# The prompt's query tiles in the sparse attention, taken from the first to the last

## The chip, the core and the metric

One core of one Trainium2 chip runs the program. It has a matmul engine (TensorE, PE in the profile, PEld for its weight loads), VectorE (DVE), ScalarE (ACT), GpSimd (POOL), SyncE (SP, which here only issues transfers), and 16 DMA engines that move data between device memory and the on-chip memory. The metric is the device time of one execution in microseconds (us). TensorE's clock has two levels, 2.4 and 1.2 GHz; the profile's granted clock of a stretch is 1.00 at the first and 0.50 at the second.

## The reference

Two layers of a decoder trunk, for a prompt group (512 tokens of one sequence) and a sample group (8 sequences of 4 new tokens with 2048 past ones), which share the weights. A layer is a SwiGLU block, a mixer and a second SwiGLU block, each followed by a layer norm. The mixer has three parts; the one that matters here is an attention with 8 query heads over 2 key heads of 64 channels, in three branches (compressed blocks, selected blocks, sliding window), each with its own keys and values:

```python
def _mixer_prompt(h, P):
    ...
    o_c, o_s = _cmp_slc_prompt(q, keys)
    o_w = _window_prompt(q, kw_, vw_)
    o_nsa = _gate_merge(gates, o_c, o_s, o_w)
    o_gm = _gmlp(gu, gv, ws, gb)
    ...
    o_pool = _pool(z_ext, 0, pw, ps)
    y = jnp.concatenate([o_nsa, o_gm, o_pool], -1) @ w_o
```

For the prompt the selection takes every block, since there are only 8 of them and 16 may be taken, so both the selected and the window branch are causal attention over all earlier tokens: a query tile of 128 tokens attends to 1, 2, 3 or 4 key blocks of 128. For the sample group the same three branches run over paged caches of 2048 past tokens, with a real choice of 16 among 33 blocks, which needs a ranking.

## The kernel before

Each engine has its own program, written out by hand, and semaphores tie them together. Per layer they run the first SwiGLU block, the input projection, the rotary embedding and the turning of rows into columns, the prompt's compressed branch (`prompt_compressed`), the stage that the change touches (`prompt_attention`), then gating and pooling, the output projection and the second SwiGLU block.

`prompt_attention` exists once for each of PE, ScalarE and VectorE. It runs over 64 units, u = 0 to 63: the query tile t is the outermost index, then the head group g (4), the branch (selected or window), and the key head. Two units with neighbouring u make a pair w = u // 2; buffers alternate by u or w. A pair passes through these steps:

- PE, `pair_scores(w)`: the scores of 128 queries against (t + 1) x 128 keys for both key heads, and the triangle mask, two small matmuls with `TRI`. It waits until ScalarE has read the scores of the pair before.
- VectorE, `maxima(u)` at L2092: the row maxima, read from the score bank.
- ScalarE: the exponential into one of four buffers `pbufs` (three in `WO`, one in `H`), with the row sum beside it.
- VectorE, `weights(u)` at L2099 and L2102: reciprocal of the row sum, then scaling by it and by the gate.
- PE, `turn(u)` at L1042: t + 1 transposes of 128 x 128. ScalarE copies them out (`turned`).
- PE, `times_v(w)`: 2 (t + 1) products with the values; VectorE adds the finished sum of both branches to the output rows in `pj` (`take(i)`, once in two pairs).

The tile of a unit comes from one function, `tile_of`, and in `take` from an expression of its own. Before the change both give t = 3 for the first 16 units (four key blocks, 512 columns) and t = 0 for the last 16 (one key block, 128 columns).

Into this loop the attention of the sample group is threaded: a table `AT` gives a unit number for each of its pieces, and each engine runs its part of a piece when its loop reaches that u. The positions:

```python
AT = dict(keys_1=0, cmp_scores=1, cmp_softmax=2, cmp_weights=4, cmp_turn=5, cmp_columns=6, cmp_outputs=7, cmp_take=8,
          importance=9, rank_ties=10, rank=11, spread_selection=13, mask=14, keys_2=4, keys_3=10, win_scores=17,
          win_rows=18, win_exp=19, win_turn=21, win_columns=22, win_values=26, win_take=27, slc_rows_0=20, slc_exp_0=21,
          slc_rows_1=22, slc_exp_1=23, slc_turn_0=27, slc_values_0=34, slc_values_1=39, slc_turn_1=41,
          slc_values_2=48, slc_values_3=55, slc_take=56, turn_outputs=58, take_outputs=59)
```

The pieces named `keys_n` are scores against half of the paged keys `slc_k` of four sequences, `win_scores` and `win_values` work on the window's keys and values, and `slc_values_0` to `slc_values_3` on the paged values `slc_v`, in the same halves. All these operands pass through one buffer of two halves, `CR` (inside `M` in the profile). A half is loaded only when PE has given it back (`cr_freed`, counted in the order keys, window, values), and a page of 64 KB is one DMA, 32 of them for a half, of which SP issues 16 and POOL 16, one after the other.

Of the kernel before, what the change touches and what calls it, by code (L numbers as in the profile page):

```python
# [40 lines left out]
NT = TP // P  # L41
# [54 lines left out]
def at(l, per_layer, n):  # L96

    return l * per_layer + n
# [6 lines left out]

def tile_of(u):

    return NT - 1 - u // 16


def step(l, steps, name):
# [4 lines left out]
def build(nc, x_in, wi, wo, cmp_t, slc_k, slc_v, win_k, win_v, win_rows, hist_rows, table, par, consts, tri,  # L116
# [4 lines left out]
    with ctx:  # L121
# [396 lines left out]
        def _(pe):  # L518
# [501 lines left out]
            def prompt_attention(l, pieces):  # L1020
                def unit(u):
                    return tile_of(u), u // 4 % 4, u // 2 % 2, u % 2
# [185 lines left out]
        def _(act):  # L1208
# [278 lines left out]
            def prompt_attention(l, pieces):  # L1487
                def turned(u):
                    t, w = tile_of(u), u // 2
                    n = (t + 1) * P  # L1490
                    act.wait_ge(pt_ready, at(l, 64, u + 1))
                    if w >= 2:
                        act.wait_ge(pv_done, at(l, 32, w - 1))
                    af(ptbuf[:, w % 2, 0:t + 1, u % 2 * P:(u % 2 + 1) * P],
                       PS[:, 2 + u % 2, 0:n].rearrange("p (c n) -> p c n", n=P), ACT.Copy).then_inc(ptc_ready, 1)

                for u in range(64 + 3):
                    if u >= 3:
                        turned(u - 3)
                    if u < 64:  # L1500
                        n = (tile_of(u) + 1) * P
                        act.wait_ge(nm_ready, at(l, 64, u + 1))
                        if u >= 4:
                            act.wait_ge(pt_ready, at(l, 64, u - 3))
                        af(pbufs[u % 4][:, 0:n], PS[:, u % 2, 0:n], ACT.Exp, bias=nmx[:, u:u + 1],
                           accum_out=den[:, u:u + 1]).then_inc(p_ready, 1)
                    if u in pieces:
                        pieces[u]()
# [59 lines left out]
        def _(dve):  # L1568
            V = nc.vector

            def settle():

                dve.drain()  # L1573

            def tt(out, a, b, op):
                return V.tensor_tensor(out, a, b, op)  # L1576
# [511 lines left out]
            def prompt_attention(l, pieces):  # L2088
                def maxima(u):
                    n = (tile_of(u) + 1) * P  # L2090
                    dve.wait_ge(sc_ready, at(l, 64, u + 1))
                    V.tensor_reduce(nmx[:, u:u + 1], PS[:, u % 2, 0:n], X, ALU.max, negate=True).then_inc(nm_ready, 1)  # L2092

                def weights(u):

                    t, g, br, kv = tile_of(u), u // 4 % 4, u // 2 % 2, u % 2
                    n = (t + 1) * P
                    dve.wait_ge(p_ready, at(l, 64, u + 1))
                    V.reciprocal(w8[:, u % 2:u % 2 + 1], den[:, u:u + 1])  # L2099
                    settle()  # L2100
                    gt = C_GT + 3 * (4 * kv + g) + br + 1
                    V.tensor_scalar(pbufs[u % 4][:, 0:n], pbufs[u % 4][:, 0:n], w8[:, u % 2:u % 2 + 1],  # L2102
                                    pj[:, t, gt:gt + 1], ALU.mult, ALU.mult).then_inc(weighted, 1)

                def take(i):

                    t, g = NT - 1 - i // 4, i % 4
                    dve.wait_ge(pv_done, at(l, 32, 2 * i + 2))
                    o = pj[:, t, g * P:(g + 1) * P]
                    tt(o, o, PS[:, 4, 0:P], ALU.add)  # L2110
                    dve.drain().then_inc(o_freed, 1)

                for u in range(64 + 4):
                    if 2 <= u <= 64 and u % 2 == 0:
                        weights(u - 2)
                        weights(u - 1)
                    if u < 64 and u % 2 == 0:
                        maxima(u)
                        maxima(u + 1)
                    if u >= 7 and (u - 7) % 4 == 0:  # L2120
                        take((u - 7) // 4)
                    if u in pieces:
                        pieces[u]()
# [237 lines left out]
```

## Time and profile before

| | us |
|---|---|
| median of 3 runs | 2740.72 |
| lowest, highest | 2735.7, 2741.63 |
| the profiled execution | 2744.07 |
| its span in the trace | 2742.3 |
| PE busy | 2564.1 (94%) |
| DVE busy | 1024.1 (37%) |
| ACT busy | 700.2 (26%) |
| POOL busy | 326.4 (12%) |

The span is the time from the first to the last recorded instruction of one profiled execution. Busy shares are averages over stages with different limits: in the large matmul stages PE has hardly a gap, while in the attention stages, whose rows follow further down, three engines take turns. An idle time in brackets behind a row is what the engine waited just before that instruction, and what ended it.

### The profile page before, as it was taken

What the parts mean: (1) busy time and instruction counts of PE and PEld (TensorE: products, weight loads), DVE (VectorE), ACT (ScalarE), POOL (GpSimd) and SP (SyncE); (2) the same over time, 40 slices, a digit from 0 to 9 for tenths busy, and PEclk for the clock granted to TensorE, in tenths of its full rate; (3) what the DMA queues carried; (4) which work ended last, traced back from release to release, by engine and by line L of the source; (5) the groups of instructions that cost most, each with busy time, mean ns of one, the idle gap of its engine ahead of it and who ended that gap; (6) DMA issues with size and microseconds to landing.
All of it is one profiled execution on the core that took longest, in us unless ns stands there. A gap on an engine that the chain in (4) does not pass through costs nothing.

```text
span 2742.3 us, 47362 instructions
## 1 busy us (share of the span) xinstructions
PE 2564.1 (94%) x17900; PEld 2320.5 (85%) x17900; DVE 1024.1 (37%) x1888; ACT 700.2 (26%) x1107; POOL 326.4 (12%) x323
## 2 busy tenths in 40 slices
PE   8999999998887899999999999999988878999997
PEld 8999888797455889999999997888964558999997
DVE  2222121526564552233442221116356636422424
ACT  3121010322352342223332211004124523321312
POOL 0000000033232200002100000000342312000031
PEclk9999999997786899999999999999978869999999
DMA  4322343122522112231223224331134312122222
GB/s 154 128 83 92 119 136 123 43 85 87 186 75 81 59 65 93 78 117 64 99 87 119 92 84 139 127 104 64 64 120 158 91 59 77 62 92 84 95 85 75
DMA packets 110028, 263.75 MB, mean 96 GB/s; under 512 B 15379, under 2 KB 85170, under 8 KB 91314
## 3 DMA queue, kind: packets, MB, share of 16 engines
q1 hardware_dynamic: 99810, 231.12, 24.6%
q0 software_dynamic: 10080, 30.73, 3.5%
q8 instruction: 94, 1.54, 0.2%
q14 instruction: 44, 0.36, 0.0%
HBM read 256.06 MB, written 14.24 MB: 99 GB/s over the span
## 4 chain that ended last, share of the span: by engine, by line
PE 79%; DVE 7%; issue 5%; SPq 3%; ACT 2%; POOLq 1%; PEld 1%; DVEq 1%; DMA 1%; POOL 0%; PEldq 0%; ACTq 0%
PE PS L520 77%; PEld PS L520 1%; SPq L335 1%; DVEq L1573 1%; POOLq L448 1%; DVE x L1728 1%; DVE xs L1718 1%; SPq L346 1%; DVE Z L1576 1%; SPq L331 1%; PE PS L1042 1%; DVE x L1576 0%; DVE Z L1923 0%; DVE Z L1724 0%; POOLq L452 0%
## 5 line engine op out<-in xcount | busy, mean ns | idle before, releaser
L520 PE MATMUL PS<-xs,wi_hi 128*128 128x272 f32 x5376 | 1012.0, 288 | 2.5 <-DVE wi_lo L1576 2.5
L520 PE MATMUL PS<-xs,wi_lo 128*128 128x272 f32 x2944 | 854.9, 290 | 0.0
L520 PEld LDWEIGHTS PS<-xs,wi_hi 128*128 128x128 f32 x5376 | 843.7, 188 | 2.9 <-issue 2.9
L520 PEld LDWEIGHTS PS<-xs,wi_lo 128*128 128x128 f32 x2944 | 559.4, 190 | 0.0
L1576 DVE TENSOR_TENSOR wi_lo<-WI,wi_hi 128x2048 fp32r<-128x2048 f32 x80 | 183.4, 2292 | 402.4 <-ACT wi_hi L1210 402.4
L520 PE MATMUL PS<-H,WO 128*128 128x272 f32 x1408 | 327.5, 394 | 1.5
L520 PEld LDWEIGHTS PS<-H,WO 128*128 128x128 f32 x1408 | 266.1, 190 | 60.9 <-issue 7.0
L1210 ACT ACTIVATE wi_hi<-WI 128x2048 fp32r<-128x2048 f32 x80 | 153.3, 1916 | 319.2 <-DMA WI<-wi_dram 319.2
L439 POOL TENSOR_TENSOR wo_lo<-WO,wo_hi 128x2816 fp32r<-128x2816 f32 x20 | 125.8, 6288 | 805.0 <-ACT wo_hi L1210 805.0
L520 PE MATMUL PS<-wo_hi,xs 128*128 128x352 f32 x768 | 194.1, 330 | 13.6 <-DVE xs L1718 8.3
L520 PE MATMUL PS<-h_hi,wo_lo 128*128 128x272 f32 x704 | 202.7, 288 | 0.0
L520 PE MATMUL PS<-h_hi,wo_hi 128*128 128x272 f32 x704 | 202.5, 288 | 0.0
L520 PE MATMUL PS<-h_lo,wo_hi 128*128 128x272 f32 x704 | 201.7, 287 | 0.0
L1599 DVE SCALAR_TENSOR_TENSOR H<-Z,PS 128x544 f32 (+1 forms) x88 | 63.5, 721 | 333.0 <-ACT Z L1210 333.0
L1645 DVE SCALAR_TENSOR_TENSOR x<-x,PS 128x544 f32 (+1 forms) x38 | 27.4, 722 | 401.9 <-PE PS L520 399.8
L1210 ACT ACTIVATE Z<-PS 128x544 f32<-128x544 f32 (+1 forms) x92 | 57.2, 625 | 461.2 <-PE PS L520 461.2
L520 PE MATMUL PS<-M,WI 128*128 128x256 f32 (+1 forms) x1024 | 141.6, 357 | 17.9 <-DMA M<-slc_v_dram 14.5
L520 PEld LDWEIGHTS PS<-wo_hi,xs 128*128 128x128 f32 x768 | 137.7, 191 | 19.9 <-DVE xs L1718 10.9
L520 PEld LDWEIGHTS PS<-M,WI 128*128 128x128 f32 (+1 forms) x1024 | 118.2, 164 | 34.7 <-issue 15.1
L1210 ACT ACTIVATE Z<-x 128x544 f32 (+2 forms) x58 | 33.6, 579 | 441.1 <-DVEq L1648 386.8
L520 PEld LDWEIGHTS PS<-h_lo,wo_hi 128*128 128x128 f32 x704 | 132.7, 188 | 0.1
L520 PEld LDWEIGHTS PS<-h_hi,wo_hi 128*128 128x128 f32 x704 | 132.4, 188 | 0.1
(220 smaller groups left out, 3014.6 us busy)
## 6 DMA issues: line engine op xcount, KB each, us to landing
WI<-wi_dram SPq DMA_DIRECT2D x94, 1024.0 KB, 4.7
WO<-wo_dram SPq DMA_DIRECT2D x42, 1408.0 KB, 6.0
M<-cmp_t_dram SPq DMA_DIRECT2D x256, 128.0 KB, 2.3
M<-slc_k_dram SPq DMA_DIRECT2D x128, 64.0 KB, 2.2
M<-slc_k_dram POOLq DMA_DIRECT2D x128, 64.0 KB, 2.3
M<-slc_v_dram SPq DMA_DIRECT2D x128, 64.0 KB, 2.1
M<-slc_v_dram POOLq DMA_DIRECT2D x128, 64.0 KB, 2.3
o_win_s_dram<-win_rows_dram POOLq DMA_DIRECT2D x2, 4064.0 KB, 3.8
```

The costliest lines, as they stand in the source:

```text
L331: pages = nc.values_load_multi_w_load_instructions(pt_sb[0:1, ds(first + LOT * g, LOT)], engines=[mybir.EngineType.SP], min_val=0, max_val ...
L335: sp.dma_start(CR[:, p, ds((LOT * g + j) * width, width)], src[ds(l * NPHYS + page, 1), :, :].rearrange("o p n -> p (o n)")).then_inc(cr_f ...
L346: sp.dma_start(CR[:, h, ds((LOT * j + n) * P, P)], src[ds(l * NPHYS + page, 1), :, :].rearrange("o p n -> p (o n)")).then_inc(cr_full[h], 16)
L439: nc.gpsimd.tensor_tensor(wo_lo[:, p, :], WO[:, p, :], wo_hi[p][:, :].bitcast(F32), ALU.subtract).then_inc(wo_split, 1)
L448: pages = nc.values_load_multi_w_load_instructions(pt_sb[0:1, ds(4 * NPG * a + NPG * j + LOT * h, LOT)], engines=[mybir.EngineType.Pool], ...
L520: return nc.tensor.matmul(out, lhsT, rhs, start=start, stop=stop, skip_group_check=True)
L1042: last = nc.tensor.transpose(PS[:, 2 + u % 2, c * P:(c + 1) * P], pbufs[u % 4][:, c * P:(c + 1) * P], ident)
L1210: return nc.scalar.activation(out, in_, func, **kw)
L1573: dve.drain()
L1576: return V.tensor_tensor(out, a, b, op)
L1599: V.scalar_tensor_tensor(h[:, ds(2 * i + p, 1), :].rearrange("p o (a t) -> p (o a) t", a=2), sil[:, p, :, :], 0.5, PS[:, 4 * p + 2:4 * p + ...
L1718: V.scalar_tensor_tensor(xs[:, 1, k, sl], x[:, k, sl], lnp[:, s, 1, k:k + 1], xs[:, 0, k, sl].bitcast(F32), ALU.add, ALU.subtract).then_in ...
```

## The change

Two expressions change. The first 16 units now belong to the first query tile, which has one key block, and the last 16 to the last tile, which has four. The positions of the sample group's pieces, the buffers, the semaphores and the number of steps stay as they are.

```diff
 def tile_of(u):
 
-    return NT - 1 - u // 16
+    return u // 16
...
                 def take(i):
 
-                    t, g = NT - 1 - i // 4, i % 4
+                    t, g = i // 4, i % 4
                     dve.wait_ge(pv_done, at(l, 32, 2 * i + 2))
```

On PE the stage begins as follows. In a row, `PS<-M 128x512` are the prompt's scores (128 queries by 512 keys) and `M,Qblk` the sample group's scores (32x512 is a piece `keys_n`, 32x127 the compressed ones). Rows with - are of before, rows with + of the change.

```order
-L520 MATMUL PS<-M 128x512 x2
+L520 MATMUL PS<-M 128x128 x2
 L520 MATMUL PS<-TRI 128x128 x2
 L520 MATMUL PS<-M,Qblk 32x512 x8
 L520 MATMUL PS<-M,Qblk 32x127 x8
```

The prompt's scores shrink to a quarter, and the sample group's two pieces stand where they stood.

Near the end of the stage on PE, around the last value piece `slc_values_3` (`M,WI 32x128 x32`), with L1042 the transposes and `WO,H` the products with the values, before the change:

```order
L1042 MATMUL PS<-C,WO 128x128
L520 MATMUL PS<-WO,H 64x128 x2
L1042 MATMUL PS<-C,WO 128x128
L520 MATMUL PS<-M,WI 32x128 x32
L520 MATMUL PS<-M 128x128 x2
```

The same place on PE with the change:

```order
L1042 MATMUL PS<-C,WO 128x128 x4
L520 MATMUL PS<-WO,H 64x128 x8
L1042 MATMUL PS<-C,WO 128x128 x4
L520 MATMUL PS<-M,WI 32x128 x32
L520 MATMUL PS<-M 128x512 x2
```

The piece keeps its place between the same steps; each step around it has four times the transposes, products and score columns.

On VectorE in the first quarter, at the end of the ranking of the sample group's blocks (the rows with 64x30), before the change:

```order
L1988 TENSOR_REDUCE Z<-Z 64x30
L1990 TENSOR_SCALAR Z<-Z 64x30
L2099 RECIPROCAL sm<-sm 128x1
L2102 TENSOR_SCALAR WO<-WO,sm,H 128x512
L2099 RECIPROCAL sm<-sm 128x1
L2102 TENSOR_SCALAR H<-H,sm 128x512
```

The same place on VectorE with the change:

```order
L1988 TENSOR_REDUCE Z<-Z 64x30
L1990 TENSOR_SCALAR Z<-Z 64x30
L2099 RECIPROCAL sm<-sm 128x1
L2102 TENSOR_SCALAR WO<-WO,sm,H 128x128
L2099 RECIPROCAL sm<-sm 128x1
L2102 TENSOR_SCALAR H<-H,sm 128x128
```

The ranking is unchanged, and the scalings of the units behind it are a quarter as wide.

## Rows read from the trace of the kernel before

**Rows 1.** Busy time by stretch: from:to, length, PE, PEld, DVE, ACT, POOL, clock, DMA, GB/s.

```profile
709.52:755.34 45.82, 36.79 (x299) 19.96 (x299) 30.42 (x72) 22.38 (x56) 8.59 (x16) 0.89 0.47 154
755.34:804.12 48.78, 39.90 (x323) 25.59 (x323) 32.09 (x72) 24.62 (x63) 12.42 (x24) 0.79 0.22 60
804.12:830.67 26.55, 23.55 (x300) 15.59 (x300) 16.25 (x52) 15.66 (x55) 12.91 (x24) 1.00 0.43 122
830.67:867.81 37.14, 24.95 (x248) 15.82 (x248) 14.66 (x63) 10.36 (x51) 9.24 (x18) 0.70 0.24 65
867.81:902.89 35.08, 31.83 (x146) 25.00 (x146) 11.42 (x29) 8.54 (x16) 4.50 (x1) 0.50 0.16 60
2062.08:2113.01 50.93, 41.25 (x299) 22.57 (x299) 29.71 (x70) 22.43 (x55) 11.38 (x21) 0.81 0.56 181
2113.01:2162.20 49.19, 39.05 (x323) 24.95 (x322) 32.56 (x73) 24.78 (x63) 12.38 (x24) 0.83 0.21 61
2162.20:2188.74 26.54, 23.57 (x301) 15.61 (x301) 16.18 (x52) 15.67 (x55) 12.73 (x24) 1.00 0.43 122
2188.74:2224.94 36.20, 21.84 (x248) 14.10 (x248) 14.60 (x63) 10.35 (x51) 9.43 (x18) 0.76 0.22 65
```

**Rows 2.** Timeline of PE, layer 0, first score matmuls: start, us, operation, idle before.

```profile
751.11 0.69 PE L520 MATMUL PS<-M 64*128 64x512 f32 x1
...
755.34 0.92 PE L520 MATMUL PS<-M 64*128 64x384 f32 x4 [0.64 <-ACT H L1210]
...
761.33 0.92 PE L520 MATMUL PS<-M 64*128 64x384 f32 x4
...
764.71 0.92 PE L520 MATMUL PS<-M 64*128 64x384 f32 x4 [0.41 <-ACT H L1210]
...
812.06 0.70 PE L520 MATMUL PS<-M 64*128 64x256 f32 x4
...
814.77 0.70 PE L520 MATMUL PS<-M 64*128 64x256 f32 x4 [0.61 <-ACT WO L1210]
...
840.41 0.49 PE L520 MATMUL PS<-M 64*128 64x128 f32 x4 [0.33 <-ACT H L1210]
...
842.62 0.49 PE L520 MATMUL PS<-M 64*128 64x128 f32 x4 [0.74 <-ACT WO L1210]
...
859.28 0.65 PE L520 MATMUL PS<-M 64*128 64x128 f32 x4 [0.53 <-ACT H L1210]
...
862.14 0.80 PE L520 MATMUL PS<-M 64*128 64x128 f32 x4 [0.32 <-ACT WO L1210]
```

**Rows 3.** Timeline of PE in both attention stages: waits, and the window's values.

```profile
747.32 1.12 PE L1042 MATMUL PS<-C,WO 128*128 128x128 f32 x4 [4.11 <-DVE WO L2102]
...
793.70 1.51 PE L520 MATMUL PS<-M,Z 128*32 128x128 f32 x32
...
850.52 3.64 PE L520 MATMUL PS<-M,WI 128*32 128x128 f32 x64 [6.44 <-DMA M<-slc_v_dram]
...
2079.47 1.92 PE L520 MATMUL PS<-M,Qblk 128*32 128x512 f32 x16 [1.29 <-DMA M<-slc_k_dram]
```

**Rows 4.** Timeline of POOL in layer 0: its last page load of the stage.

```profile
848.35 0.54 POOL L452 DMA_DIRECT2D M<-slc_v_dram  x1 [0.17 <-issue]
```

**Rows 5.** Timeline of DVE, layer 0, four blocks and one: scaling and maxima.

```profile
747.41 0.55 DVE L2102 TENSOR_SCALAR H<-H,sm 128x512 f32<-128x512 f32 x1
747.87 1.28 DVE L2092 TENSOR_REDUCE sm<-PS 128x1 f32<-128x512 f32 x2
...
843.31 0.49 DVE L2092 TENSOR_REDUCE sm<-PS 128x1 f32<-128x128 f32 x2
...
844.50 0.35 DVE L2102 TENSOR_SCALAR WO<-WO,sm,H 128x128 f32<-128x128 f32 x1
```

**Rows 6.** Busy time by stretch in layer 0's last quarter, columns as in rows 1.

```profile
846.00:856.00 10.00, 5.36 (x75) 4.34 (x75) 0.58 (x4) 0.33 (x2) 2.22 (x5) 0.50 0.26 66
...
860.00:868.00 8.00, 6.33 (x30) 2.92 (x28) 4.00 (x17) 2.95 (x14) 0.00 (x0) 0.50 0.01 2
```

## Prediction

> **What bounds the kernel now.** I read the profile in this order: first busy time by stretch over the two attention stages [rows 1], then the matmul timeline for how long one step of the attention takes at each tile size [rows 2], then the waits of the matmul engine on transfers and the queue that issues those transfers [rows 3, 4], then VectorE's instructions at the two ends of the tile sizes [rows 5], and the granted clock around the longest wait [rows 6]. The change touches only the stage in which the prompt's attention runs, once in each layer, so only these two stages count: 158.3 us in layer 0 (709.52 to 867.81) and 162.9 us in layer 1 (2062.08 to 2224.94), together 12% of the span.
>
> A stage consists of 64 units, two of which (the two key heads) make a pair; 16 units, eight pairs, make a quarter with one query tile. Quarters now have 4, 3, 2 and 1 key blocks. Their lengths are 45.8, 48.8, 26.6 and 37.1 us in layer 0, and 50.9, 49.2, 26.5 and 36.2 us in layer 1 [rows 1]. What is odd is that the smallest tile has the third longest quarter. A pair alone, where no piece of the sample group stands beside it, takes from its first score matmul to that of the next pair 4.23 us with four blocks (751.11 to 755.34), 3.38 with three, 2.71 with two and 2.21 with one [rows 2]. Eight of each make 33.8, 27.0, 21.7 and 17.7 us. What is left of each quarter are the sample group's pieces, which hang on the unit's number and not on the tile: 12.0, 21.8, 4.9 and 19.4 us in layer 0, and 17.1, 22.2, 4.8 and 18.5 us in layer 1. So a pair is bound by its own loop (scores, maxima on VectorE, exponentials on ScalarE, next scores), and a quarter by that loop plus whatever the sample group puts into it.
>
> In the last quarter it is transfers that do so. In each layer the matmul engine waits twice there for pages of `slc_v`, the longer time 6.44 us in layer 0 [rows 3]. Those pages come in four halves into two buffers. A half is issued page by page, and POOL issues the last page of the last half only at 848.35 [rows 4]. Three halves follow each other with no room between them from the end of the window's value matmuls (793.70 + 1.51 = 795.2) to the restart at 850.52: 55.3 us [rows 3], whatever the matmul engine does meanwhile. Small tiles run ahead of that queue; large ones would not.
>
> **The change part by part.** No instruction is added or removed, and no step is moved against another: for unit u every engine does the same, with its sizes mirrored. The four pure sums stay 100.2 us. What moves is which pieces stand beside which tile. New quarters, from the first:
>
> Quarter 1, one block. 17.7 us of pairs plus the pieces' 12.0. But a short pair hides less of a piece. VectorE's own work in a pair falls from 1.28 for two maxima and 0.55 for each of two scalings to 0.49 and 0.35 [rows 5], by 1.2 us, where the pair falls by 2.0: 0.8 us less room in each. Seven pairs by 0.8 give 5.5 us (bounds: 0, and 11 if the matmul engine's room is missed as well; I take the middle, since VectorE's ranking of the blocks holds the matmul engine up for 4.11 us even beside the long pairs, rows 3). 35.2 us in layer 0. In layer 1 there is one more thing: a half of the keys (`slc_k`) lands at 2079.47, 17.4 us into the stage, and the engine waited 1.29 us for it [rows 3]. It is issued before the stage, so an earlier arrival finds it no earlier: two short pairs bring at most 4 us more of waiting, of which I take 1.8, because the stage's first matmuls run at the low clock in either order. 17.7 + 17.1 + 5.5 + 1.8 = 42.1 us.
>
> Quarter 2, two blocks. 21.7 + 21.8 = 43.5 us, and 21.7 + 22.2 = 43.9. VectorE is filled here by the window's and selection's rows (32.1 of 48.8 us, rows 1), so I leave the pieces' cost as it is.
>
> Quarter 3, three blocks. 27.0 + 4.9 = 31.9, and 27.0 + 4.8 = 31.8 us.
>
> Quarter 4, four blocks. 33.8 us of pairs. The second value piece takes 3.64 us, at the low clock [rows 3, 6]; beside a long pair I take 1.2 each (from 0, hidden in the loop, to 3.64, with none hidden; nearer the low end, as at 1.00 it is shorter and a long pair leaves the engine some idle time: 36.8 us busy in the first quarter's 45.8, pieces included, rows 1). Turning the sample's outputs adds 0.4. The drain after the last pair's scores was 867.81 - 862.14 = 5.7 us with one block, mostly a chain of small steps; with four I take 7.3 (from 5.7 to 5.7 x 4.23 / 2.86 = 8.4), which is 3.1 over a pair. 33.8 + 2.4 + 0.4 + 3.1 = 39.7 us, provided no transfer is waited for.
>
> Is it? The window's values end 39.9 us into quarter 2; the new one is shorter by 0.67 for each of the five and a half pairs ahead of it, so 36.2 us in. From the stage's start that is 35.2 + 36.2 = 71.4, and with 55.3 the last half is there at 126.7 us. It is wanted at 35.2 + 43.5 + 31.9 + 1.2 + 3 x 4.23 + about 3 = 127.5 us. In layer 1: 42.1 + 36.2 + 55.1 = 133.4 against 134.7. So the wait goes, with about a microsecond to spare; each microsecond by which the pieces come nearer costs one at most. Both paths, the queue's and the engine's, end together, which bounds the gain: a still faster head would find the queue.
>
> Sum: layer 0, 35.2 + 43.5 + 31.9 + 39.7 = 150.3 against 158.3, 8.0 us less; layer 1, 42.1 + 43.9 + 31.8 + 39.7 = 157.5 against 162.9, 5.4 less. Together 13.4. The profiled execution took 2744.07 us (its span 2742.3), so 2730.7; the median of the runs lies 3.35 us lower, at 2740.72, and gives **2727.3, forecast 2727 us**.
>
> Two terms of the clock I leave at nothing. At the head: a pair with one block takes 2.21 us at the full clock and 2.86 at half of it (859.28 to 862.14, in and beside a stretch granted 0.50, the 1.2 GHz level) [rows 2, 6]. Small matmuls with waits between them may leave the first quarter at 1.2 GHz: 8 x 0.65 = 5.2 us a layer at most. At the tail: gating and pooling behind the attention are 31.8 us of matmuls in 35.1 us, all at 0.50 [rows 1]. They follow 8 us at 0.50 [rows 6]; now they follow four-block pairs, and quarter 1 of before was granted 0.89 in layer 0. If the engine arrives at the full clock, some of it is shorter: at most by half, so that a first 6 us would give back up to 3 a layer. The two have opposite signs and like sizes.
>
> The Trainium skill, "TensorE: Matmul & The Clock Gate", section "Loop structure matters more than you think", says that the loop nest decides whether matmuls stay warm, and that matmuls with a long wait between them run cold. The trace agrees for the transfer wait: 0.50 is granted from 846 to 856 us, around the 6.44 us of idle time [rows 3, 6]. By that rule the tail gains, since the wait goes, and the head loses, since its small matmuls have the same waits between them; taken for the head alone it would put the sum at 2727.3 + 10.4 = 2738.
>
> **The rivals.** (a) The head is cold. Both first quarters run at 1.2 GHz with nothing hidden: 10.4 of 13.4 us are lost, 2738, which is no change that can be measured. For it: 0.50 in 860 to 868 with exactly these pairs [rows 6], and a stage that starts after idle time. Against it: the 2.21 us pair, which did not run at 0.50 in the same quarter [rows 2], and the 512-wide key scores that stand in the first quarter.
>
> (b) Slower: the low clock reaches through quarter 2 to the window's values. Besides 5.2 us of quarter 1 that costs six two-block pairs at 2.71 x 0.65 / 2.21 = 0.8 each, 4.8 us, and up to 8 us for the wide score matmuls of keys and window, doubled: 18 us a layer. It then pays for nothing, because the transfers begin later by as much and the wait of the last quarter returns. At full price 2727 + 36 = 2763; half of it is hidden behind VectorE, which makes 2745. It ends slower by over 0.2% from 9.5 us a layer on. For it: quarter 2 had 0.79 even with three blocks [rows 1]; against it: VectorE, not the matmul engine, sets quarter 2's length.
>
> (c) More gain: the clock stays full into gating and pooling, 6 us a layer or more: 2715 and below. For it: quarter 3, without stalls, had 1.00 throughout [rows 1]; against it: the drain has half-empty microseconds.
>
> That the change doesn't do what it says is excluded by the order of instructions, which is mirrored in all three engines.
>
> **How the numbers follow.** The forecast's own case, gains of 6 to 20 us, has 0.62; (c) 0.08; (a) and milder mixtures of cold head and thin cover 0.18; (b) 0.12. A measurement of this kernel can tell about 0.2%, 5.5 us, from no change: faster 0.70, same 0.18, slower 0.12. The range: upwards the cold head and half of a lost cover, 2727 + 10 + 5 = 2742; downwards the tail's clock at 6 us a layer and the slack term at zero in one layer, 2727 - 12 - 3 = 2712. Below it I leave 0.06, above it 0.13.
>
> **What would show it.** Right: no wait on `slc_v` above 1 us in quarter 4; quarters near 35, 43, 32 and 40 us in layer 0; the wait on `slc_k` in layer 1 larger, 2 to 5 us. Wrong: a granted clock near 0.5 through the first 70 us of a stage (a, b); quarter 1 much over 35 us with VectorE full; quarter 4 with a transfer wait, which would mean that the queue of pages starts later than 72 us into the stage. Gating and pooling under 32 us would show (c).

## The result

Four runs of the changed kernel took 2698.7 to 2703.5 us, median 2700.3; the kernel before took 2738.2 beside them. The ratio is 0.9868, 95% interval 0.9842 to 0.9894. The forecast was 2727, the range 2712 to 2742: the direction was right, and the gain is more than twice the one forecast. The profiled execution took 2700.83 us, its span 2699.1 (before: 2744.07 and 2742.3).

Later I ran the changed kernel twice more, beside the experiments: 0.9910 (0.9877 to 0.9944) and 0.9877 (0.9852 to 0.9902). All 14 of its runs lie between 2697.3 and 2721.8 us, median 2705.0; the 36 runs of the kernel before lie between 2729.4 and 2745.3, median 2738.8. So the first four runs showed it at its better end, and part of this section is about why it scatters.

Busy time by stretch, changed kernel: from:to, length, PE, PEld, DVE, ACT, POOL, clock, DMA, GB/s. For each layer the four quarters, then gating and pooling; they answer to [rows 1].

```profile
699.91:741.96 42.05, 30.16 (x184) 13.81 (x185) 20.29 (x69) 13.30 (x55) 10.92 (x21) 0.62 0.64 215
741.96:788.67 46.71, 36.41 (x254) 21.52 (x255) 29.11 (x73) 20.70 (x63) 11.34 (x22) 0.69 0.20 57
788.67:819.84 31.17, 27.28 (x328) 17.78 (x328) 19.39 (x53) 18.39 (x55) 14.42 (x27) 1.00 0.42 120
819.84:859.47 39.63, 34.28 (x402) 22.30 (x402) 24.86 (x63) 20.78 (x51) 8.84 (x16) 1.00 0.19 55
859.47:882.60 23.13, 19.67 (x148) 15.07 (x146) 11.33 (x29) 8.54 (x16) 4.50 (x1) 0.86 0.25 92
2044.21:2082.57 38.36, 26.52 (x184) 11.95 (x184) 20.55 (x70) 13.24 (x56) 8.56 (x16) 0.70 0.61 198
2082.57:2127.35 44.78, 34.89 (x255) 21.16 (x255) 29.06 (x72) 20.54 (x63) 12.38 (x23) 0.70 0.27 85
2127.35:2158.51 31.16, 27.27 (x328) 17.78 (x329) 19.34 (x53) 18.39 (x55) 14.07 (x26) 1.00 0.41 114
2158.51:2198.14 39.63, 34.29 (x402) 22.31 (x402) 24.86 (x63) 20.78 (x51) 8.31 (x16) 1.00 0.18 52
2198.14:2219.39 21.25, 17.69 (x147) 14.13 (x147) 11.35 (x29) 7.65 (x14) 4.50 (x1) 1.00 0.27 100
```

The last two quarters are as forecast (31.2 and 39.6 us against 31.9 and 39.7), no wait on `slc_v` is left, and the clock is 1.00 in both. What was not forecast is the row behind them: gating and pooling took 35.1 us a layer before, at 0.50 [rows 1], and take 23.1 and 21.3 now, though the change touches none of their instructions.

The same matmuls on the timeline of PE (start, us, operation). Kernel before, layer 0: gating, the first means of pooling, and pooling's products.

```profile
868.35 8.07 PE L520 MATMUL PS<-H,PR 128*128 128x64 f32 x40 [0.58 <-DVEq L2111]
876.35 3.04 PE L520 MATMUL PS<-C,H 128*64 128x16 f32 x18
882.85 2.07 PE L520 MATMUL PS<-Z,PR 64*64 64x272 f32 x4
```

Changed kernel, layer 0:

```profile
860.07 4.34 PE L520 MATMUL PS<-H,PR 128*128 128x64 f32 x40 [0.59 <-DVEq L2111]
864.34 1.71 PE L520 MATMUL PS<-C,H 128*64 128x16 f32 x18
868.29 1.13 PE L520 MATMUL PS<-Z,PR 64*64 64x272 f32 x4
```

Each takes a little over half its time. That is the clock alone: operands, counts and order are equal. Near the end of the stage, in this execution, the clock falls again, and the last of pooling's products take what they took before:

```profile
876.28 2.03 PE L520 MATMUL PS<-Z,PR 64*64 64x272 f32 x4 [0.99 <-ACT M L1210]
```

Where the time went, in three profiles of the changed kernel against the one of before. The cuts are at gating's first matmul (before: 868.35 and 2225.50) and at the first of the output projection (902.89 and 2260.05), which is called the mixer's first matmul, or the mixer's start, from here on:

| stretch | before | first profile | second | third |
|---|---|---|---|---|
| start to layer 0's gating | 868.35 | 860.07 | 861.78 | 864.02 |
| gating and pooling, layer 0 | 34.54 | 22.53 | 22.55 | 32.13 |
| mixer of layer 0 to layer 1's gating | 1322.61 | 1316.13 | 1318.92 | 1321.50 |
| gating and pooling, layer 1 | 34.55 | 20.66 | 22.50 | 21.11 |
| mixer of layer 1 to the end | 482.25 | 479.71 | 481.45 | 481.34 |

The first and third rows hold the attention. Together they lose 14.8, 10.3 and 5.4 us, where the forecast was 13.4. The second and fourth lose 25.9, 24.0 and 15.9 us, where the forecast was nothing, with 3 a layer as a bound. The last loses 2.5 in the first profile, where the output projection too starts at the full clock (its first two matmuls take 0.52 us, against 0.82 before and in the other two), and 0.8 and 0.9 in the others. From the stage's start to gating's first matmul the two attention stages take 322.3 us together before, and 314.7, 308.3 and 315.8 now: 6.4 to 14.0 less, so the forecast's 13.4 at best. What is missing from the forecast is the clock in the stage behind.

### The profile page after: what moved, and what is told of

It reads as the page before. It is cut to its first block, busy times and chain, and to the rows that moved or that the text cites. A ratio compares the mean times of both kernels' runs of the same rounds, so it can differ in the third digit from the quotient of the medians.

```text
span 2699.1 us, 47362 instructions
## 1 busy us (share of the span) xinstructions
PE 2527.3 (94%) x17900; PEld 2286.6 (85%) x17900; DVE 1025.7 (38%) x1888; ACT 700.0 (26%) x1107; POOL 325.0 (12%) x323
## 4 chain that ended last, share of the span: by engine, by line
PE 81%; DVE 7%; issue 3%; SPq 3%; ACT 2%; DMA 1%; DVEq 1%; PEld 1%; PEldq 0%; POOL 0%; ACTq 0%; POOLq 0%
PE PS L520 79%; SPq L335 1%; SPq L346 1%; PEld PS L520 1%; DVEq L1573 1%; DVE x L1728 1%; ACT WO L1210 1%; PE PS L1042 1%; DVE xs L1718 1%; DVE sm L2092 1%; DMA M<-slc_k_dram 1%; SPq L331 1%; DVE Z L1576 1%; DVE x L1576 0%; DMA WI<-wi_dram 0%
## 5 line engine op out<-in xcount | busy, mean ns | idle before, releaser
L520 PE MATMUL PS<-wo_hi,xs 128*128 128x352 f32 x768 | 194.0, 330 | 13.8 <-DVE xs L1718 8.3
L520 PE MATMUL PS<-M,WI 128*128 128x256 f32 (+1 forms) x1024 | 136.1, 335 | 3.1 <-DMA M<-cmp_t_dram 3.1
L520 PEld LDWEIGHTS PS<-h_hi,wo_lo 128*128 128x128 f32 x704 | 132.3, 188 | 0.0
```

The costliest lines, as they stand in the source:

```text
L520: return nc.tensor.matmul(out, lhsT, rhs, start=start, stop=stop, skip_group_check=True)
```

## Experiments

Two theories for the shorter gating and pooling were tested first. **Dense end:** the last pairs of the attention decide the level at which the clock enters gating; four-block pairs keep it up, one-block pairs let it fall. **The wait:** it is the idle time on `slc_v` [rows 3] that pulls the clock down for all that follows, and it is gone. In the changed kernel both come together; four kernels take them apart.

**Four blocks last, but with waits.** Both places that compute the tile (`tile_of` and the DVE's `take`) go through a table:

```diff
+ORDER = (2, 1, 0, 3)
...
-    return u // 16
+    return ORDER[u // 16]
...
-                    t, g = i // 4, i % 4
+                    t, g = ORDER[i // 4], i % 4
```

> Order of query tiles 3, 2, 1, 4 key blocks (the changed kernel: 1, 2, 3, 4). The last quarter is the changed kernel's, but the light third quarter (17.7 + 4.9 = 22.6 us) makes the slc_v wait return: the last half of the pages is there about 78 + 55 = 133 us into the stage and is wanted at about 127. Theory (dense end): the clock in gating and pooling is set by how dense the attention's last pairs are. Four-block pairs follow the wait, so gating and pooling take 21 to 24 us a layer, as in the changed kernel, in spite of a slc_v wait of 4 to 8 us; time about 2700 to 2712. Rival (the wait): it is the slc_v wait that lowers the clock for what follows; the wait is back, so gating and pooling take 33 to 35 us; time 2722 to 2732.

It took 2712.6 us, ratio 0.9898 (0.9881 to 0.9914), 0.6 above the range given to the first theory and far below that of the second. Layer 0: last quarter, gating and pooling by stretch.

```profile
821.54:867.69 46.15, 36.38 (x383) 22.85 (x383) 25.18 (x65) 20.16 (x51) 11.58 (x22) 0.89 0.23 65
867.69:888.40 20.71, 17.68 (x147) 14.11 (x147) 10.91 (x28) 7.64 (x14) 4.50 (x1) 1.00 0.26 102
```

And its waits on `slc_v` on the timeline of PE:

```profile
808.89 3.25 PE L523 MATMUL PS<-M,WI 128*32 128x128 f32 x64 [2.22 <-DMA M<-slc_v_dram]
...
827.19 0.76 PE L523 MATMUL PS<-H 32*128 32x128 f32 x2 [2.66 <-DMA M<-slc_v_dram]
...
844.38 1.95 PE L523 MATMUL PS<-M,WI 128*32 128x128 f32 x64 [0.75 <-DMA M<-slc_v_dram]
```

The waits are back, 5.6 us in three pieces (I had expected 4 to 8 at one place), and gating runs at 1.00 all the same. From the stage's start to gating's first matmul the attention takes 158.0 us in either layer (before: 158.8 and 163.4), and the 5.4 us of layer 1 are lost ahead of it, where the stage begins 6.8 us later behind the mixer's start. Of the 29.5 us that the profiled execution gains, 13.8 and 13.9 are in gating and pooling.

**One block last, without a wait.** The other way round, with the same edit and `ORDER = (1, 2, 3, 0)`:

> Order of query tiles 2, 3, 4, 1 key blocks. The pages of slc_v are there about 135 us into the stage and are wanted at about 138, so there is no wait above 1 to 2 us, but the last quarter consists of one-block pairs. Theory (dense end): one-block pairs leave the matmul engine idle between steps, the clock falls in the last quarter although nothing waits for a transfer, and gating and pooling take 30 to 35 us a layer; with an attention of about 152 to 156 us a layer the time is 2712 to 2728. Rival (the wait): no wait, so the clock stays full, gating and pooling take 21 to 24 us; time 2690 to 2702.

2730.1 us, ratio 0.9966 (0.9949 to 0.9983). The last quarter, gating and pooling of layer 0:

```profile
832.06:859.51 27.45, 23.13 (x268) 14.64 (x269) 15.11 (x65) 11.22 (x51) 4.42 (x9) 0.81 0.16 45
859.51:894.06 34.55, 31.83 (x146) 25.00 (x147) 11.01 (x28) 8.54 (x16) 4.50 (x1) 0.50 0.16 61
```

No transfer is waited for at all, the attention is 8.6 us shorter than before in layer 0 (150.2 against 158.8, to gating's first matmul) and 9.8 in layer 1, and yet gating and pooling take their old 34.5 us. The wait is not the cause. The kernel before points the same way in layer 1: behind its wait of 8.05 us, which ends at 2208.38, the clock is full again before it falls in the one-block pairs, ahead of gating at 2225.50:

```profile
2211.20:2217.90 6.70, 4.95 (x53) 2.84 (x45) 4.58 (x21) 2.29 (x12) 0.00 (x0) 1.00 0.00 0
2218.00:2260.05 42.05, 37.02 (x174) 27.45 (x170) 14.51 (x42) 11.50 (x30) 4.50 (x1) 0.50 0.14 51
```

The time of the kernel with one block last is 2 us above the range that I gave this theory, whose lower part had assumed a gating of 30.

**The old order, the last value piece three pairs later.**

```diff
-          slc_values_2=48, slc_values_3=55, slc_take=56, turn_outputs=58, take_outputs=59)
+          slc_values_2=48, slc_values_3=61, slc_take=62, turn_outputs=64, take_outputs=65)
```

> The kernel before with its order 4, 3, 2, 1 kept; only the last value piece of the sample group and the three steps behind it come six units (three pairs) later: slc_values_3 at 61 instead of 55, slc_take 62, turn_outputs 64, take_outputs 65. The wait of 6.4 us on slc_v becomes 0 to 2 us, since three one-block pairs (6.6 us) run while the pages come; the attention is shorter by 0 to 6 us a layer, since the steps behind the last piece then stand at the end. Theory (dense end): gating and pooling stay at 32 to 35 us; time 2724 to 2738. Rival (the wait): gating and pooling fall to 21 to 24 us; time 2700 to 2712.

2725.2 us, ratio 0.9943 (0.9925 to 0.9960). The wait in layer 0, then the last quarter, gating and pooling:

```profile
850.65 3.64 PE L520 MATMUL PS<-M,WI 128*32 128x128 f32 x64 [1.02 <-DMA M<-slc_v_dram]
```

```profile
830.85:860.91 30.06, 23.43 (x248) 15.08 (x249) 15.29 (x65) 10.61 (x51) 9.26 (x18) 0.75 0.29 81
860.91:895.46 34.55, 31.83 (x147) 25.00 (x147) 10.93 (x28) 8.54 (x16) 4.50 (x1) 0.50 0.16 61
```

The wait of 6.44 [rows 3] is 1.02, the last quarter 7.6 us shorter (30.06 against 37.68 to the same matmul), and gating and pooling stay at 34.5. So what the wait costs stays inside the attention (the shorter waits on `slc_v` explain 6.4 of the 7.6 us), and nothing of it reaches the stage behind.

**The old order, its gaps filled.** Behind the wait, each unit gets one matmul whose result nobody reads:

```diff
+                    if u >= 56:
+                        mm(PS[:, 7, 0:384], ident, kT[:, 0, 0:384], True, True)
```

> The kernel before with its order 4, 3, 2, 1 and its slc_v wait kept; from unit 56 on, behind the wait, each unit gets one more matmul of 128x384 into a PSUM bank that nothing reads there (11 a layer, about 0.65 us each at the full clock, twice that at half of it): work that the result doesn't use. Theory (dense end): the added matmuls close the gaps of the one-block pairs, the clock is full when the attention ends and gating and pooling take 21 to 26 us a layer (9 to 14 less), against 2 to 9 us a layer more in the last quarter; time 2715 to 2735. Rival (the wait): matmuls behind the wait change nothing of it, gating and pooling stay at 33 to 35 us; time 2740 to 2756.

2714.8 us, ratio 0.9906 (0.9881 to 0.9930): 24 us faster by more work. The wait in layer 0, then the last quarter, gating and pooling, and the last 8 us ahead of gating:

```profile
845.34 3.22 PE L520 MATMUL PS<-M,WI 128*32 128x128 f32 x64 [7.69 <-DMA M<-slc_v_dram]
```

```profile
825.55:863.69 38.14, 26.71 (x270) 16.59 (x271) 15.56 (x66) 10.60 (x51) 9.26 (x18) 0.91 0.22 64
863.69:884.34 20.65, 17.78 (x147) 14.16 (x147) 10.67 (x27) 7.65 (x14) 4.50 (x1) 0.95 0.27 103
855.69:863.69 8.00, 7.92 (x41) 3.84 (x42) 3.96 (x17) 2.97 (x14) 0.00 (x0) 1.00 0.00 0
```

The same 8 us of the kernel before:

```profile
860.35:868.35 8.00, 6.04 (x29) 2.89 (x29) 3.91 (x16) 2.95 (x14) 0.00 (x0) 0.50 0.01 2
```

With 7.92 us of 8 busy instead of 6.04 the level is 1.00 instead of 0.50, the wait of 7.69 us notwithstanding, and gating and pooling take 20.65 us in layer 0 and 20.58 in layer 1. The order of tiles is the old one, so this kernel measures what the clock is worth without it, net of what the added matmuls cost (the last quarter of layer 1 is 4.2 us longer): some 24 us of median. The kernel with the late value piece measures an attention without its wait, at the low clock behind it: 13.5 us. The two make 37, and the changed kernel gains 34 (median of its 14 runs against that of 36). In all four kernels gating went with the tiles or the filling at the end, and in none with the wait: dense end holds, the second theory has fallen.

The next four ask about what remained: the scatter, and the first quarter, which took 42.05 us in layer 0 where 35.2 was forecast.

**The changed kernel again.**

> The changed kernel once more, unchanged. In its first profile the attention of layer 0 began at 699.9 us, in the kernel before at 709.5, though no instruction ahead of it differs: prompt_compressed had the full clock there in the one and half of it in the other, and in layer 1 the other way round. Theory (chance): the clock in prompt_compressed changes from run to run, so here layer 0 may start near 700 or near 710, and in layer 1 from the mixer's start to the attention's 1152 to 1166 us; gating and pooling 20.5 to 23 us in both layers; 2694 to 2712 us. Rival (caused by the order of tiles): layer 0 starts at 699 to 701 again and layer 1 takes 1161 to 1163.

2713.4 us, 2703.7 to 2719.0, of which the upper end lies above the 2712 that I gave either way. Layer 0's first quarter by stretch, and its wait for keys:

```profile
707.64:743.12 35.48, 27.96 (x184) 13.14 (x184) 20.30 (x69) 13.17 (x55) 8.55 (x16) 0.69 0.62 205
```

```profile
731.93 3.21 PE L520 MATMUL PS<-M,Qblk 128*32 128x512 f32 x16 [1.23 <-DMA M<-slc_k_dram]
```

Ahead of the stage, the last eight products of prompt_compressed took:

```profile
698.97 7.19 PE L520 MATMUL PS<-WO,H 31*128 31x512 f32 x8
```

The first profile had, on the timeline of PE, for these eight and for the keys:

```profile
694.64 3.79 PE L520 MATMUL PS<-WO,H 31*128 31x512 f32 x8
...
715.60 3.64 PE L520 MATMUL PS<-M,Qblk 128*32 128x512 f32 x16 [5.16 <-DMA M<-slc_k_dram]
```

So the clock in prompt_compressed, ahead of the attention, differs between executions of one and the same program: the stage began at 699.9, 707.6 and 710.2 us in the three profiles. Little of that reaches the end. An earlier start meets the keys' pages before they have landed: the wait is 5.16, 1.23 and 1.09 us, and the second quarter begins at 742.0, 743.1 and 745.6. The 9.6 us by which the first profile started ahead of the kernel before are therefore chance, not the change, and most of them were given back at once.

**Two score pieces later.** If it is the pages that make the first quarter long, wanting them later should help.

```diff
-          ... keys_2=4, keys_3=10, win_scores=17,
+          ... keys_2=8, keys_3=14, win_scores=17,
```

> The changed kernel with two score pieces later: keys_2 at unit 8 (was 4), keys_3 at 14 (was 10). Theory (the first quarter is long because small tiles reach the slc_k pages before they land): the waits of 5.2 us in layer 0 and 1.6 + 5.4 in layer 1 fall under 1.5 each, the first quarter goes from 42.0 and 38.4 to about 35 to 38 and 33 to 36, time 4 to 10 us under the changed kernel's. Rival (clock and VectorE set the first quarter): the waits go, but the quarter stays within 1.5 us, or what is won comes back as a wait on slc_v in the last quarter; time within 3 us of the changed kernel's.

2705.3 us, ratio 0.9872 (0.9847 to 0.9898). The first two quarters, and gating and pooling, of layer 0:

```profile
699.76:738.09 38.33, 28.34 (x185) 14.31 (x185) 21.31 (x73) 13.17 (x55) 10.94 (x21) 0.66 0.59 186
738.09:781.50 43.41, 33.10 (x255) 20.11 (x254) 28.17 (x69) 20.80 (x64) 11.32 (x22) 0.76 0.35 109
...
853.15:885.35 32.20, 29.48 (x147) 22.65 (x147) 10.91 (x28) 8.54 (x16) 4.50 (x1) 0.54 0.17 66
```

After an equally early start (699.8 us) the waits on `slc_k` are gone and gating begins at 853.15 instead of 860.07: 6.9 us, of which the first quarter gave 3.7, a little less than the first theory has, and the second 3.3, which neither has. In layer 1, where the stage starts later relative to its pages, nothing is won (first quarter 40.08, against 38.4, 37.6 and 43.3 in the changed kernel). In both layers the matmul engine now waits 6.58 us for VectorE, behind the ranking that the score piece used to stand beside. In layer 0:

```profile
730.84 0.48 PE L1042 MATMUL PS<-C,WO 128*128 128x128 f32 x1 [6.58 <-DVE WO L2102]
```

The first profile of the changed kernel waited 2.94 us at that place. So the pages held the first quarter up where it started early for them, and behind them stands VectorE, which the rival named. The time, 8 us under that of the changed kernel on the same chip, is not clear of the scatter of the two (2697.9 to 2708.2 against 2703.7 to 2719.0). One thing I had not looked for: layer 0's gating took 32.2 us here, after four-block pairs.

**Two blocks first.** `ORDER = (1, 0, 2, 3)`, edit as above.

> Order of query tiles 2, 1, 3, 4 key blocks (the changed kernel: 1, 2, 3, 4). Theory (in the first two quarters the sample group's pieces, transfers and VectorE set the length, so the tile's size weighs little in the first and more in the second): the first quarter stays at 38 to 43 us, as with two blocks first (39.7 and 43.5 in the order 2, 3, 4, 1), the second is 2 to 5 us shorter than the 46.7 and 44.8 with two blocks; gating and pooling 20.5 to 23; time 0 to 8 us under the changed kernel's. Rival (pairs and pieces add up, as the prediction took it): the sum of the two quarters doesn't change, time within 2 us.

2707.9 us, ratio 0.9905 (0.9876 to 0.9935), from 2698.9 to 2727.1. The first two quarters of layer 0:

```profile
707.98:749.05 41.07, 32.20 (x222) 15.59 (x223) 23.51 (x70) 16.43 (x55) 8.60 (x16) 0.75 0.52 176
749.05:790.46 41.41, 29.11 (x227) 18.39 (x226) 25.99 (x73) 18.03 (x63) 10.93 (x21) 0.72 0.22 61
```

82.5 us for both, against 82.6 in the second profile of the changed kernel with the same start (35.48 + 47.07): pairs and pieces add up, as the prediction took it. In layer 1 it is 79.8 against 82.7, a gain of 2.9. The runs show no difference.

**prompt_compressed filled.**

```diff
                 slc_scores(l, 0)
+                for n in range(2):
+                    mm(PS[:, n, 0:384], ident, kT[:, 0, 0:384], True, True)
```

> The changed kernel with two more matmuls of 128x384 in prompt_compressed, behind the first score piece, where the matmul engine waits 1.9 us for VectorE; their results are overwritten unread. Theory (prompt_compressed is at a boundary of the clock, and closing that gap takes it to the full clock every time): the matmuls behind take half their time in both layers, the attention of layer 0 begins near 700 to 702, that of layer 1 about 8 to 10 us earlier than in the changed kernel; 2685 to 2698 us, and with less scatter. Rival (the gap doesn't matter, chance decides elsewhere): starts scatter between 700 and 712 as before, and the added matmuls cost 0 to 2 us a layer: 2698 to 2712.

2709.0 us, ratio 0.9888 (0.9867 to 0.9909), in the rival's range. Layer 0 began at 699.4, as the theory has it; layer 1 took 1162.4 us from the mixer's start, which is inside the 1159.5 to 1164.8 of the changed kernel's three profiles. There the clock rose behind the added matmuls and fell again. On the timeline of layer 1, the added ones and the products with the compressed values that follow, first group and last:

```profile
2033.13 1.69 PE L520 MATMUL PS<-M,C 128*128 128x384 f32 x4
...
2037.34 1.95 PE L520 MATMUL PS<-WO,H 31*128 31x512 f32 x4 [0.52 <-DVE WO L2082]
...
2045.73 7.19 PE L520 MATMUL PS<-WO,H 31*128 31x512 f32 x8
```

One gap filled does not settle the clock there. Whether it raises the odds can't be told from one profile.

The last four ran beside each other: the changed kernel, its attention's end filled, and two versions that put the edits together.

> The changed kernel a third time, beside the versions below on the same chip. Its eight runs so far lie from 2698.7 to 2719.0 us. Theory (a boundary of the clock, crossed by chance): 2698 to 2720 again, median 2700 to 2713; gating and pooling either 20.5 to 23 us or, in some layers, 32. Rival (the first four runs at 2699 to 2704 are the kernel's time, and the second four were disturbed): all within 2698 to 2705.

2706.4 us, from 2697.3 to 2721.8: it scatters as before. The slowest of them is the profiled one, and its gating and pooling show much of why, layer 0 on the timeline of PE:

```profile
864.02 5.65 PE L520 MATMUL PS<-H,PR 128*128 128x64 f32 x40 [0.58 <-DVEq L2111]
869.60 3.04 PE L520 MATMUL PS<-C,H 128*64 128x16 f32 x18
876.10 2.07 PE L520 MATMUL PS<-Z,PR 64*64 64x272 f32 x4
```

Gating began at the full clock and lost it on the way (5.65 us lies between 4.34 and 8.07), and the rest has the kernel before's durations.

**The attention's end filled.**

```diff
+                    if u in (61, 63, 65, 66):
+                        mm(PS[:, 7, 0:384], ident, kT[:, 0, 0:384], True, True)
```

> The changed kernel with four more matmuls of 128x384 at the end of the attention (behind units 61, 63, 65 and 66, where the matmul engine waits 0.6 to 1.0 us each time), into a PSUM bank that nothing reads there. Theory (dense end): the last ten microseconds have no gap left, so the clock is full through gating and pooling in both layers, 20.5 to 21.2 us, never 22.5 or 32; the attention is 0 to 1.5 us a layer longer; median 0 to 6 us under the changed kernel's, and no run above 2712. Rival (gating's own gaps decide, not the attention's end): gating and pooling still take 22.5 or 32 us in some layers; time within 3 us of the changed kernel's and the same scatter.

2704.6 us, 2700.1 to 2710.5, ratio 0.9878 (0.9861 to 0.9894). Gating and pooling of both layers, and the 8 us ahead of the first:

```profile
852.42:874.75 22.33, 19.52 (x146) 14.98 (x146) 10.66 (x27) 8.54 (x16) 4.50 (x1) 0.87 0.25 95
844.42:852.42 8.00, 7.83 (x74) 5.13 (x73) 3.73 (x10) 3.61 (x8) 0.00 (x0) 1.00 0.01 2
```

```profile
2196.05:2217.18 21.13, 18.38 (x147) 14.50 (x147) 10.67 (x27) 8.18 (x15) 4.50 (x1) 0.92 0.26 101
```

The median is no other than the changed kernel's; the highest run is 11 us lower. I had expected 22.5 never to come, and it came: within pooling the clock still dips. What stays away is the 32 us, here and in the other filled kernels below; with three layers of 32 in 14 without the filling and none in 8 with it, chance is not excluded.

All layers profiled, by what stands at the attention's end (gating's first matmul to the mixer's first, us):

| end of the attention | gating and pooling |
|---|---|
| one-block pairs, not filled (before, one block last, late value) | 34.5 in all 6 layers |
| four-block pairs, not filled (changed kernel 3 times, four last, keys later, two first, prompt_compressed filled) | 20.7 to 21.1 in 7 layers, 22.5 in 4, 32.1 to 32.2 in 3 |
| filled (old order filled, end filled, the two below) | 20.6 to 21.1 in 6 layers, 22.3 and 22.4 in 2 |

**The edits together.** Tiles 2, 1, 3, 4, later keys, and the filled end:

> Three edits on the changed kernel together: query tiles 2, 1, 3, 4; keys_2 at 8 and keys_3 at 14; the four matmuls at the attention's end. If the three gains add up, the attention (start to gating) takes 148 to 152 us a layer instead of 154 to 160, gating and pooling 20.5 to 21.2: 2688 to 2698 us. If the pages of slc_v, whose transfers start later with the later keys, take the gain back, the last quarter shows waits of 2 to 5 us on slc_v, and the time is within 3 us of the kernel with the end filled alone.

2695.0 us, 2694.5 to 2701.0, ratio 0.9841 (0.9827 to 0.9855), against 0.9877 (0.9852 to 0.9902) for the changed kernel beside it. The attention isn't the 148 to 152 us I had expected; from the stage's start to gating it is 157.9 and 153.4. Layer 0's third quarter:

```profile
781.16:814.97 33.81, 29.58 (x319) 19.26 (x319) 19.39 (x53) 18.12 (x55) 15.38 (x29) 0.90 0.42 117
```

What it has is the earlier start kept (gating of layer 0 begins at 855.5, against 860.1 to 864.0) and no 32 us. And with the two matmuls in prompt_compressed as well:

> The kernel with the three edits, and the two matmuls of 128x384 in prompt_compressed as well. If these raise the clock in prompt_compressed more often than not, the attention starts earlier and, as the keys' pages are no longer wanted so soon, the earlier start is kept: 2 to 10 us under the kernel with three edits, 2680 to 2694. If they only cost their own time: 0 to 3 us above it.

2694.6 us, ratio 0.9838 (0.9823 to 0.9852): the same within its scatter. These two are the fastest versions, about 11 us under the changed kernel on the same chip by their medians, though the intervals of the ratios just touch. How the 11 us divide among the edits was not settled.

## Why the prediction was right and wrong

**The quarters were right in the main.** Third and fourth: 31.2 and 39.6 in either layer and in all three profiles, against 31.8 to 31.9 and 39.7. The first of layer 0: forecast 35.2, measured 35.5 and 35.4 when the stage starts at 707 us or later, and 42.0 in the execution that started early and waited for keys. Of layer 1: forecast 42.1, of which 1.8 for a wait on `slc_k`; measured 38.4, 37.6 and 43.3, with waits of 1.6, none and 7.7. Without the wait that is 36 to 38 us against 40.3, so the pieces' share there was put too high. That layer 0's sum came out is in part luck: 5.5 us were put in for VectorE's room beside short pairs and nothing for a low clock, and the clock was at 0.62 to 0.69; no run tells the two apart. The second was 0.9 to 3.6 us longer than forecast (46.7 to 47.1 against 43.5, and 44.8 to 47.3 against 43.9), at a clock of 0.68 to 0.70. It is the one quarter that was under-estimated throughout.

**The transfer chain was right.** No wait on `slc_v` was left in the last quarter, as forecast, and with a light third quarter ahead of it (four blocks last) waits of 5.6 us returned, though in three pieces, where the same 55.3 us had given about 6 in one.

**Cold head (a, b) did not decide.** The clock was low in the first two quarters (0.62 to 0.70, against 0.79 to 0.89 before [rows 1]), so the condition came true, but most of the price did not: where the pages don't hold them up, the two light quarters of layer 0 take 82.5 us, 3.8 over the forecast, and those of layer 1 82.7, 3.3 under it.

**The step that failed** is the term of the clock at the tail, which was left at nothing: "If the engine arrives at the full clock, some of it is shorter: at most by half, so that a first 6 us would give back up to 3 a layer." The mechanism is there, and the size is not. I took gating and pooling, a stage of small matmuls, for one that brings the clock down by itself after a few microseconds, because its row stood at 0.50. That row could not say so: it had been entered at 0.50. Of the 14 layers that followed four-block pairs without a filling, 7 kept the full clock through the stage or all but its last matmuls (20.7 to 21.1 us), 4 through most of it (22.5), and 3 lost it early (32). In the three profiles of the changed kernel the term measured 12.0 to 13.9 us a layer in five layers and 2.4 in the one where the clock fell early; the sum had nothing for it and 3 as its bound, and the lower end of the range took 6. Rival (c) was this case and had a chance of 0.08 and the same mis-sized price. The lower end also takes 3 us for "the slack term at zero in one layer"; if that is the 5.5 us put in for VectorE's room, the end should have been 2710, which is still above the 2700 measured. What would have shown the size in the rows of before: PE is busy 31.8 of 35.1 us there [rows 1], so the stage is bound by its matmuls, and the upper bound of a full clock is half of 31.8, 16 us a layer, not half of 6. The range should have reached down by 2 x 16 us, and no row excluded that.

The place where I looked for a lower clock's cause, the wait on `slc_v` [rows 3, 6], was the wrong one, too: with the wait shortened to 1.0 us gating stays at half the clock, and with a wait of 7.7 us and filled gaps behind it, it has the full one. The Trainium skill, "TensorE: Matmul & The Clock Gate", section "Loop structure matters more than you think", has the loop nest decide whether matmuls stay warm, and I had applied it to that wait and to the head. Its example is a long wait for a transfer; here it was the one-block loop at the tail, with waits of 0.3 to 0.7 us on ScalarE and VectorE in its last 8 us, at 0.50, and at 1.00 where they were filled.

**What stays open:** why the same instructions after the same end keep the clock in one execution and lose it in another (20.7, 22.5 or 32.1 us). The traces do say where it rose and fell. The third profile, the second, and the kernel with the filled end, each in layer 0, from the clock's last rise to its fall (gating's first matmul at 864.02, 861.78 and 852.42):

```profile
784.78:866.70 81.92, 71.34 (x823) 47.39 (x815) 52.30 (x139) 43.93 (x120) 25.95 (x48) 1.00 0.29 84
...
782.36:877.93 95.57, 83.78 (x930) 57.25 (x922) 58.31 (x154) 48.30 (x127) 30.13 (x49) 1.00 0.30 90
...
773.18:868.74 95.56, 86.28 (x927) 58.42 (x928) 58.45 (x154) 48.30 (x127) 30.33 (x49) 1.00 0.29 90
```

Behind four-block pairs the clock fell 2.6 to 2.8 us behind gating's first matmul in the three layers of 32 us, 16.1 to 16.2 us behind it in the four of 22.5, 17.8 in the two of 21.1, and not before the output projection in the five of 20.7. Its last rise had stood 79.17 to 79.29 us ahead of that matmul in the three of 32; 79.35, 79.42 and twice 76.0 in the four of 22.5; 77.8 in the two of 21.1; 76.6 in three of the five of 20.7 and 35.5 to 35.6 in the other two. So layers in which the clock's changes stand alike to gating come out alike, and near 79.3 less than a tenth of a microsecond goes with 10 us. With the filled end, a rise 79.2 us ahead gave 22.3 and not 32. This order was found afterwards in the traces, and no run set the distance.

The Trainium skill, "TensorE: Matmul & The Clock Gate", section "What's actually happening", says that the moment of the switch hangs on a phase that runs on its own and does not start with the kernel. The order above is as such a phase would have it, but no run could set it.

## What to carry to other kernels

Ask of every stage at the low clock whether it is low by its own work or because it was entered low; if its matmuls fill it, half of their busy time is at stake in whatever stands ahead of it. When work of different density can be put in any order, the dense part belongs ahead of the stage that is bound by the matmul engine, and a few unread matmuls in the gaps do the same where the order is fixed. An earlier start is worth something only if the transfers behind it are early as well.

## What the runs showed of the hardware

A stage of small matmuls can stay at either level for its whole length. In the kernel before, PE is busy without a gap and is still granted 0.50 throughout:

```profile
875.00:890.00 15.00, 15.00 (x79) 11.93 (x78) 4.02 (x10) 2.66 (x3) 2.30 (x1) 0.50 0.01 2
```

With the same instructions, entered at the full clock, 1.00 was granted to the end in layer 1 of the first profile. I had thought a gapless stretch would raise the level by itself.

Added matmuls can shorten a kernel: 22 of them, 0.81 to 0.91 us each at the full clock (0.65 had been expected), took 24 us off the kernel before.

One program has the clock of a stage at one level or the other from execution to execution (prompt_compressed: the same eight matmuls in 3.79 or 7.19 us). Here that moves the start of the attention by 10 us, most of which the first quarter gives back, and the length of gating and pooling by 11.5. Of the 21.0 us between the first and the third profiled execution of the changed kernel, 10.1 lie in gating and pooling.
